# GpSimd rounds the first two units' weights ahead of the constants for later stages

## The chip, the cores and the metric

The kernel runs on one core of a Trainium2 chip. The metric is the device time of one execution in microseconds; the time of the kernel is the median over its runs. A core has TensorE (matrix products into PSUM), VectorE, ScalarE and GpSimd (elementwise work; GpSimd sees only SBUF), and SyncE, which here issues the loads of weights. Each engine works through its own queue in order; semaphores tie the queues together.

## The reference

Two blocks over a sequence of 512 tokens of width 1024, each of two layers, in float32: the first with differential and forgetting attention and a gated feed-forward part, the second with stick-breaking attention, an HGRN2 scan and squared-ReLU parts. Nearly all of the arithmetic is in the products with the weights. The first of them, which this case is about:

```
x = first_block(x, positions, attn_pre_g, w_in, ...)
    for l in range(DEPTH):
        h = rms_norm(x, attn_pre_g[l])
        proj = h @ w_in[l]                 # queries, keys, values, forget logits
        ...                                # attention, w_out, gate, up, down
return second_block(x, ...)
```

## The kernel before

**Products in three parts.** A product of float32 matrices is made from rounded halves: a matrix w is split into w_hi (rounded to fp32r) and w_lo = w - w_hi, and the activations h likewise into h_hi and h_lo; TensorE then adds h_hi w_hi + h_lo w_hi + h_hi w_lo in PSUM. A *unit* is one such product for 128 columns of weights: 8 k-tiles of 128 rows, three matmuls of 128x512 each. Its weights, 512 KB, pass through four engines: SyncE loads them into w_raw (two slots), GpSimd rounds them (w_hi), VectorE subtracts (w_lo), and TensorE multiplies (`products`, L633). A slot is loaded again once VectorE has made the low part (semaphore w_split).

**The opening.** The first four units run side by side, since the activations come tile by tile. Units 0 and 1 go to the banks acc and have their rounded weights in w_hi and w_lo; units 2 and 3 (`extra_unit`, banks po and tp) have theirs in ex_hi and ex_lo, which lie in the buffers mid_hi and mid_lo, by which names the trace shows them. `side_by_side` writes the order of TensorE: per k-tile first three matmuls of unit 0 and three of unit 1, then three of unit 2 (three k-tiles behind) and three of unit 3 (four behind), with a sum over squares (aux, L646) in between. Its queue is fixed, so it stands still at the first matmul whose operand is missing.

**VectorE in the opening** goes, in this order: h_lo of tile 0; w_lo of slots 0 and 1 (L1170); h_lo 1, a sum of squares (L1156), h_lo 2, h_lo 3, a sum, h_lo 4; mid_lo of slot 0 (L1165); h_lo 5, a sum, h_lo 6; mid_lo of slot 1; h_lo 7, a sum; then constants for the layers (L1183 to L1224), among them a reduction over the identity matrix (L1192), and the loop over layers. ScalarE makes h_hi (L1735) and squares (L1738, which wait for VectorE's sums), then the norm (L1743) once TensorE has added the squares.

**GpSimd in the opening** fills and shapes constants: `memset`s, then `affine_select`s for the identity (ident), the causal row (mask_row) and the rotation (rotT); four for the decay selector (L551, each waits for the one before); one for the mask (L554) and one for the restart row (L556) of the stick-breaking stage; twice seven for the level masks of the scan (L561, L566). The semaphore pool_consts counts 13 of them. Then come sel_r (L590, the selector rounded), the roundings of the first four units (L576: w_hi of slots 0 and 1, mid_hi of slots 0 and 1), the level and same masks (L595, L596), the forget weights (L604, L607) and the loops over all other units.

Of the kernel before, what the change touches and what calls it, by code (L numbers as in the profile page):

```python
# [24 lines left out]
ALU = mybir.AluOpType  # L25
# [87 lines left out]
HALVES = [64, 32, 16, 8, 4, 2, 1]  # L113
# [55 lines left out]
def two_blocks(nc, x, positions, attn_pre_g, w_in, forget_bias, lam_q1, lam_k1, lam_q2, lam_k2, diff_sub_g,  # L169
# [3 lines left out]
    with ExitStack() as ctx:  # L173
        def sb(name, shape, dt=F32):
            return ctx.enter_context(nc.sbuf_tensor(name, shape, dt))

        def sem(name):
            return ctx.enter_context(nc.semaphore(name))
# [8 lines left out]
        w_raw = sb("w_raw", [P, 2, 8, P])  # L187
        w_hi = sb("w_hi", [P, 2, 8, P], F32R)
# [96 lines left out]
        ex_hi = mid_hi[:, 1].rearrange("p a b -> p (a b)")[:, 2048:4096].rearrange("p (s k c) -> p s k c", s=2, k=8)  # L285
# [22 lines left out]
        w_landed = [sem("w_landed0"), sem("w_landed1")]  # L308
        w_rounded = sem("w_rounded")
        w_split = sem("w_split")  # L310
        unit_done = sem("unit_done")
# [3 lines left out]
        round_turn = sem("round_turn")  # L315
# [3 lines left out]
        pool_consts = sem("pool_consts")  # L319
# [204 lines left out]
        def _(pool):  # L524
# [20 lines left out]
                                    pattern=[[-HD, 2], [-1, ROT_HALF]], channel_multiplier=1).then_inc(pool_consts, 1)  # L545
            nc.gpsimd.affine_select(out=upper, in_=upper, compare_op=ALU.not_equal, fill=1.0, base=0,
                                    pattern=[[-HD, 2], [-1, ROT_HALF]], channel_multiplier=1).then_inc(pool_consts, 1)
            for i, row in enumerate((0, 8, HD + 1, HD + 9)):
                if i:
                    steps.wait()  # L550
                steps(nc.gpsimd.affine_select(out=sel_f, in_=sel_f, compare_op=ALU.not_equal, fill=-1.0, base=-row,  # L551
                                              pattern=[[-2, PAIRS - NDIFF], [0, P]], channel_multiplier=1))
# [14 lines left out]
                                        pattern=[[2 * h, HD // h], [0, h]], channel_multiplier=-1).then_inc(pool_consts, 1)  # L567
            pool.wait_ge(pool_consts, 6 + len(HALVES))

            def round_unit(half, slot, to, done):  # L570

                pool.wait_ge(w_landed[slot], 16 * half + 16)
                if done is not None:
                    pool.wait_ge(unit_done, done)
                pool.sem_inc(round_turn, 1)
                nc.gpsimd.tensor_scalar(to, w_raw[:, slot], 1.0, 1.0, ALU.mult, ALU.mult).then_inc(w_rounded, 1)  # L576

            def round_units(first_half, halves):

                with pool.Fori(0, halves) as i:  # L580
                    for slot in range(2):
                        half = first_half + i
                        round_unit(half, slot, w_hi[:, slot], 2 * half + slot + 1)

            def round_extra(half):

                for slot in range(2):
                    round_unit(half, slot, ex_hi[:, slot], None)

            nc.gpsimd.tensor_scalar(sel_r[:], sel_f, 1.0, 1.0, ALU.mult, ALU.mult)  # L590
            for slot in range(2):
                round_unit(0, slot, w_hi[:, slot], None)
            round_extra(1)
            for b in range(NB):
                nc.gpsimd.tensor_scalar(level_mask[:, :, b * HD:b * HD + HD], level_f, 1.0, 1.0, ALU.mult, ALU.mult)  # L595
                nc.gpsimd.tensor_scalar(same_mask[:, b * P:b * P + P], ident[:], 1.0, 1.0, ALU.mult, ALU.mult)  # L596
            with pool.Fori(0, LAYERS) as l:
                steps.enter(l, 4)

                pool.wait_ge(wf_landed, 16 * l + 16)  # L600
                pool.wait_ge(wf_done, l + 1)
                pool.sem_inc(split_turn, 1)
                for c in (0, 8, HD, HD + 8):
                    steps(nc.gpsimd.tensor_scalar(wf_raw[:, :, c:c + 8], wf_raw[:, :, P - 8:P], 1.0, 1.0, ALU.mult, ALU.mult))  # L604
                steps.wait()
                pool.sem_inc(split_turn, 1)
                nc.gpsimd.tensor_scalar(wf_hi, wf_raw[:], 1.0, 1.0, ALU.mult, ALU.mult).then_inc(wf_rounded, 1)  # L607

                half = l * (U_LAYER // 2)
                round_units(half + 2, U_GU0 // 2 - 1)  # L610
                round_extra(half + U_GU0 // 2 + 1)
                for slot in range(2):
                    round_unit(half + U_GU0 // 2 + 2, slot, w_hi[:, slot], 2 * half + U_GU0 + slot + 3)
                round_units(half + U_GU0 // 2 + 3, (U_LAYER - U_GU0) // 2 - 2)
                round_extra(half + U_LAYER // 2 + 1)
                steps.leave(LAYERS)
            round_units(U2 // 2 + 2, (U_LAST - U2) // 2 - 2)


        @block.tensor  # L620
        def _(pe):
# [362 lines left out]
            def mlp_products(i_mlp, u0, norm, a_n):  # L984
                for kind, c, u in MLP_UNITS:
                    half = (u0 + u) // 2
                    if kind == "up":
                        first = 0
                        if c == 0:
                            h_base, _, added = block2_norm(norm)  # L990
                            run(unit(half, 0, h_hi, h_lo, ready=h_ready, base=h_base))
                            ops = unit(half, 1, h_hi, h_lo)
                            run(ops[:3])
                            sum_squares(added, a_n)
                            run(ops[3:])
                            first = 1
                        with pe.Fori(first, KD // 2) as m:
                            for i in range(2):
                                run(unit(half + m, i, h_hi, h_lo))
                    elif i_mlp == 1 and c == 3:  # L1000
                        for j in range(KD):
                            if j == 0:
                                pe.wait_ge(mid_ready, MID1 + (i_mlp + 1) * (FF2 // P))
                            run(unit(half + j // 2, j % 2, mid_hi[:, c % 2], mid_lo[:, c % 2]))
                            if j >= 1:
                                result_back(j - 1, half)
                        result_back(KD - 1, half)
                    else:
                        with pe.Fori(0, KD // 2) as m:
                            pe.wait_ge(mid_ready, MID1 + i_mlp * (FF2 // P) + 8 * c + 8)  # L1010
                            for i in range(2):
                                run(unit(half + m, i, mid_hi[:, c % 2], mid_lo[:, c % 2]))
# [97 lines left out]
        def _(v):  # L1110
# [77 lines left out]
            COPY(sb_gain[:, 1:2], gains[:, G_SBK:G_SBK + 1])  # L1188

            v.wait_ge(consts_in, 16 * N_CONSTS)  # L1190
            v.wait_ge(pool_consts, 6 + len(HALVES))
            steps(v.reduce_sum(low_row, ident.rearrange("p (a b c) -> p a b c", a=2, b=HD // 8)[:, :, 1], AX_X))  # L1192
            steps(TT(lam_p, lam_in[:, 0:4:2], lam_in[:, 1:4:2], ALU.mult))
            steps.wait()
# [29 lines left out]
                steps(TS(lconst[:, l, 0:1], lconst[:, l, 0:1], -LAM_INIT[l], None, ALU.add))  # L1224

            steps.wait()

            with v.Fori(0, LAYERS) as l:
                steps.enter(l, VEC_STEPS_LAYER)
# [148 lines left out]
                for kind, c, u in FFN_ORDER:  # L1378
                    first, n = FF1_CHUNKS[c]
                    half = half0 + u // 2  # L1380
# [749 lines left out]
```

## Time and profile before

| | us |
|---|---|
| median of 3 runs (lowest to highest) | 2709.44 (2707.68 to 2710.03) |
| the profiled execution, its own time | 2704.35 |
| its span, first to last instruction | 2702.6 |
| TensorE busy (matmuls) | 2606.3 |
| VectorE busy | 1651.4 |
| ScalarE busy | 748.6 |
| GpSimd busy | 456.5 |
| mean granted clock of TensorE | 0.985 |

In the trace PE is TensorE (PEld its loads of weights into the array), DVE VectorE, ACT ScalarE, POOL GpSimd, SP SyncE. An L number is a line of the kernel before. Times in the rows count from the start of the span. The granted clock is 1.00 at 2.4 GHz and 0.50 at 1.2 GHz. A busy share is an average over the whole span; this case turns on its first 50 us, where each row is read by itself.

### The profile page before, as it was taken

How to read it: one execution, taken by the hardware profiler on the slowest of the kernel's cores; microseconds unless marked ns; L12 is line 12 of the kernel's file. 1: busy time of each engine (PE TensorE's matmuls, PEld its weight loads, DVE VectorE, ACT ScalarE, POOL GpSimd, SP SyncE). 2: the span in 40 equal slices, each digit the busy share in tenths (PEclk: the TensorE clock that was granted, in tenths of full speed). 3: DMA queues.
4: the chain of work that ended last, by engine and by line, in shares of the span. 5: the costliest groups of instructions: out<-in, count | busy, mean ns of one | idle time of the engine just before them, and what ended most of it. 6: DMA issues, size and time to landing. Idle time of an engine off the chain costs nothing.

```text
span 2702.6 us, 38398 instructions
## 1 busy us (share of the span) xinstructions
PE 2606.3 (96%) x12250; PEld 2058.9 (76%) x12250; DVE 1651.4 (61%) x2625; ACT 748.6 (28%) x1391; POOL 456.5 (17%) x454
## 2 busy tenths in 40 slices
PE   8999899999899989999899989999999999999999
PEld 5776688887577668888766658888888887788887
DVE  6754666454775566645567776544458888564452
ACT  3333232120333333212145541100025555210000
POOL 4111111112111111212201101111211111112111
PEclk9999999999899999999989999999999999999999
DMA  3221233333122123333312113333332221233333
GB/s 110 55 63 53 76 90 100 94 97 99 48 62 63 55 70 98 96 94 101 93 40 63 54 32 93 101 94 95 99 94 63 63 62 47 78 94 101 93 101 94
DMA packets 417270, 214.80 MB, mean 79 GB/s; under 512 B 6819, under 2 KB 416014, under 8 KB 417166
## 3 DMA queue, kind: packets, MB, share of 16 engines
q1 hardware_dynamic: 416144, 212.89, 27.3%
q8 instruction: 59, 0.97, 0.2%
q10 hardware_dynamic: 1022, 0.58, 0.1%
q14 instruction: 45, 0.37, 0.0%
HBM read 211.34 MB, written 2.10 MB: 79 GB/s over the span
## 4 chain that ended last, share of the span: by engine, by line
PE 84%; DVE 7%; ACT 4%; issue 3%; POOL 1%; DVEq 0%; ACTq 0%; POOLq 0%
PE acc L633 71%; PE sc L740 2%; PE sc L1051 1%; PE tp L633 1%; PE tp L763 1%; PE po L786 1%; PE po L633 1%; ACT scratch L1916 1%; ACT scratch L1914 1%; DVE scratch L1440 1%; PE aux L646 1%; PE tp L902 1%; DVE xT L1359 1%; DVE w_lo L1170 1%; PE po L773 0%
## 5 line engine op out<-in xcount | busy, mean ns | idle before, releaser
L633 PE MATMUL acc<-h_hi,w_hi 128*128 128x512 f32 x1968 | 811.0, 412 | 31.0 <-DVE h_lo L1148 24.4
L576 POOL TENSOR_SCALAR w_hi<-w_raw 128x1024 fp32r<-128x1024 f32 x390 | 418.7, 1074 | 2200.4 <-PE acc L633 2130.3
L633 PE MATMUL acc<-h_lo,w_hi 128*128 128x512 f32 x1968 | 775.0, 394 | 0.0
L633 PE MATMUL acc<-h_hi,w_lo 128*128 128x512 f32 x1968 | 775.0, 394 | 0.0
L1170 DVE TENSOR_TENSOR w_lo<-w_raw,w_hi 128x1024 fp32r<-128x1024 f32 x390 | 477.6, 1225 | 76.3 <-POOL w_hi L576 76.2
L633 PEld LDWEIGHTS acc<-h_hi,w_hi 128*128 128x128 f32 x1968 | 373.2, 190 | 142.6 <-issue 40.4
L633 PE MATMUL acc<-mid_hi,w_hi 128*128 128x512 f32 x1120 | 440.4, 393 | 7.3 <-DVE mid_lo L1701 3.2
L633 PE MATMUL acc<-mid_lo,w_hi 128*128 128x512 f32 x1120 | 440.0, 393 | 0.0
L633 PE MATMUL acc<-mid_hi,w_lo 128*128 128x512 f32 x1120 | 438.2, 391 | 0.0
L633 PEld LDWEIGHTS acc<-h_lo,w_hi 128*128 128x128 f32 x1968 | 373.8, 190 | 80.5 <-issue 10.6
L633 PEld LDWEIGHTS acc<-h_hi,w_lo 128*128 128x128 f32 x1968 | 372.8, 189 | 81.6 <-issue 1.4
L633 PEld LDWEIGHTS acc<-mid_hi,w_hi 128*128 128x128 f32 x1120 | 211.0, 188 | 55.6 <-DVE w_lo L1170 4.6
L633 PEld LDWEIGHTS acc<-mid_lo,w_hi 128*128 128x128 f32 x1120 | 211.4, 189 | 45.2 <-issue 2.4
L633 PEld LDWEIGHTS acc<-mid_hi,w_lo 128*128 128x128 f32 x1120 | 211.2, 189 | 44.3 <-issue 0.8
L1513 DVE TENSOR_TENSOR xT<-xT,acc 128x512 f32 (+1 forms) x80 | 55.0, 688 | 201.7 <-PE acc L633 201.7
L1977 ACT ACTIVATE mid_hi<-scratch 128x512 f32 x64 | 40.5, 633 | 471.9 <-DVE scratch L1552 471.9
L1549 DVE TENSOR_TENSOR scratch<-acc,rstd 128x512 f32<-128x512 f32 x64 | 44.3, 692 | 130.5 <-PE acc L633 122.0
L1295 DVE CUSTOM_DVE_ANT_0 scratch<-sc,mask_row 128x128 f32<-128x128 f32 (+3 forms) x128 | 62.4, 487 | 80.8 <-PE sc L740 41.3
L1827 ACT ACTIVATE scratch<-scratch,stat 128x128 f32<-128x128 f32 (+3 forms) x128 | 72.0, 563 | 134.7 <-DVE stat L1295 134.7
L1885 ACT ACTIVATE mid_hi<-scratch 128x512 f32 x44 | 27.8, 632 | 202.9 <-DVE scratch L1400 202.9
L1738 ACT ACTIVATE scratch<-yT 128x512 f32 x32 | 20.2, 632 | 208.7 <-DVE yT L1368 137.4
L1393 DVE TENSOR_TENSOR scratch<-acc,rstd 128x512 f32<-128x512 f32 x42 | 29.0, 691 | 76.4 <-PE acc L633 76.4
(316 smaller groups left out, 2665.1 us busy)
## 6 DMA issues: line engine op xcount, KB each, us to landing
w_raw<-in_mlp_w_dram SPq DMA_DIRECT2D x128, 512.0 KB, 4.1
w_raw<-in_w_in_dram SPq DMA_DIRECT2D x48, 512.0 KB, 3.9
w_raw<-in_w_gate_dram SPq DMA_DIRECT2D x44, 512.0 KB, 3.7
w_raw<-in_w_up_dram SPq DMA_DIRECT2D x44, 512.0 KB, 3.7
w_raw<-in_w_down_dram SPq DMA_DIRECT2D x32, 512.0 KB, 4.1
w_raw<-in_hg_w_in_dram SPq DMA_DIRECT2D x32, 512.0 KB, 4.0
w_raw<-in_sb_w_qkv_dram SPq DMA_DIRECT2D x24, 512.0 KB, 3.8
w_raw<-in_w_out_dram SPq DMA_DIRECT2D x16, 512.0 KB, 4.1
```

The costliest lines, as they stand in the source:

```text
L576: nc.gpsimd.tensor_scalar(to, w_raw[:, slot], 1.0, 1.0, ALU.mult, ALU.mult).then_inc(w_rounded, 1)
L633: mm = pe.matmul(bank[:], w[:, k], r[:, k], start=(k == 0 and i == 0), stop=(k == k_tiles - 1 and i == 2))
L646: pe.matmul(aux[:], ones[:, 0:P], pair_sum[q % 2], start=(q == 0), stop=last).then_inc(aux_done if last else square_summed, 1)
L740: mm = pe.matmul(sc[m][:, 0:n], qT[p % 2][r, t * P:t * P + P], kT[p % 2][r, 0:n], start=True, stop=(p < NDIFF))
L1170: TT(w_lo[:, slot], w_raw[:, slot], w_hi[:, slot].bitcast(F32), ALU.subtract).then_inc(w_split, 1)
L1295: v.tensor_tensor_reduce(prob[k % 4][:, 0:n], sc[k % 2][:, 0:n], mask_row[:, S - n:S], 1.0, BIG, ALU.add, ALU.min, stat[:, k % 4:k % 4 + 1 ...
L1393: TT(up, banks[1][:], rstd[:], ALU.mult).then_inc(evacuated[1], 1)
L1513: TT(dst, dst, acc[slot][:], ALU.add).then_inc(evacuated[slot], 1)
L1549: TT(gate, acc[i][:], rstd[:], ALU.mult).then_inc(evacuated[i], 1)
L1827: ACTV(prob[k % 4][:, 0:n], prob[k % 4][:, 0:n], ACT.Exp, bias=stat[:, k % 4:k % 4 + 1], scale=-1.0, accum_out=stat[:, 4 + k % 4:5 + k % 4 ...
L1885: ACTV(mid_hi[:, c % 2, ds(j, 1)], hid, ACT.Copy).then_inc(mid_hi_ready, 1)
L1977: ACTV(mid_hi[:, c % 2, ds(2 * m + i, 1)], hid, ACT.Copy).then_inc(mid_hi_ready, 1)
```

## The change

GpSimd makes the two w_hi roundings right behind the three constants that the opening itself needs, ahead of the selects for the decay selector and the later masks. The two mid_hi roundings come behind those selects, and sel_r behind them. VectorE waits for one count of pool_consts ahead of its reduction over the identity, and for all 13 ahead of the loop over layers. The functions `round_unit`, `round_units` and `round_extra` move up in the text, unchanged.

```
             nc.gpsimd.affine_select(out=upper, in_=upper, compare_op=ALU.not_equal, fill=1.0, base=0,
                                     pattern=[[-HD, 2], [-1, ROT_HALF]], channel_multiplier=1).then_inc(pool_consts, 1)
+            def round_unit(half, slot, to, done):
...
+            for slot in range(2):
+                round_unit(0, slot, w_hi[:, slot], None)
             for i, row in enumerate((0, 8, HD + 1, HD + 9)):
...
             pool.wait_ge(pool_consts, 6 + len(HALVES))
...
+            round_extra(1)
             nc.gpsimd.tensor_scalar(sel_r[:], sel_f, 1.0, 1.0, ALU.mult, ALU.mult)
-            for slot in range(2):
-                round_unit(0, slot, w_hi[:, slot], None)
-            round_extra(1)
             for b in range(NB):
...
             v.wait_ge(consts_in, 16 * N_CONSTS)
-            v.wait_ge(pool_consts, 6 + len(HALVES))
+            v.wait_ge(pool_consts, 1)
             steps(v.reduce_sum(low_row, ident.rearrange("p (a b c) -> p a b c", a=2, b=HD // 8)[:, :, 1], AX_X))
...
             steps.wait()
+            v.wait_ge(pool_consts, 6 + len(HALVES))
 
             with v.Fori(0, LAYERS) as l:
```

GpSimd's queue in the opening, before: from the last select that the opening needs (rotT) to the roundings and the first mask. Here mid_hi holds the extra units' weights, and scratch the selector and level masks in the making.

```order
L546 AFFINE_SELECT rotT<-rotT 128x2x8
L551 AFFINE_SELECT scratch<-scratch 128x512
L551 AFFINE_SELECT scratch<-scratch 128x512 [waits pool_step] x3
L554 AFFINE_SELECT sb_mask<-sb_mask 128x128
L556 AFFINE_SELECT sb_restart<-sb_restart 128x512
L561 AFFINE_SELECT scratch<-scratch 128x64 x7
L566 AFFINE_SELECT scratch<-scratch 128x64 [waits pool_step]
L566 AFFINE_SELECT scratch<-scratch 128x64 x6
L590 TENSOR_SCALAR sel_r<-scratch 128x512 [waits pool_consts]
L576 TENSOR_SCALAR w_hi<-w_raw 128x1024 [waits w_landed0]
L576 TENSOR_SCALAR w_hi<-w_raw 128x1024 [waits w_landed1]
L576 TENSOR_SCALAR mid_hi<-w_raw 128x1024 [waits w_landed0]
```

The same stretch of GpSimd's queue in the changed kernel, with that kernel's line numbers (L554 is the rounding there, L573 to L588 the selects):

```order
L546 AFFINE_SELECT rotT<-rotT 128x2x8
L554 TENSOR_SCALAR w_hi<-w_raw 128x1024 [waits w_landed0]
L554 TENSOR_SCALAR w_hi<-w_raw 128x1024 [waits w_landed1]
L573 AFFINE_SELECT scratch<-scratch 128x512
L573 AFFINE_SELECT scratch<-scratch 128x512 [waits pool_step] x3
L576 AFFINE_SELECT sb_mask<-sb_mask 128x128
L578 AFFINE_SELECT sb_restart<-sb_restart 128x512
L583 AFFINE_SELECT scratch<-scratch 128x64 x7
L588 AFFINE_SELECT scratch<-scratch 128x64 [waits pool_step]
L588 AFFINE_SELECT scratch<-scratch 128x64 x6
L554 TENSOR_SCALAR mid_hi<-w_raw 128x1024 [waits pool_consts,w_landed0]
L554 TENSOR_SCALAR mid_hi<-w_raw 128x1024 [waits w_landed1]
```

Both w_hi roundings moved ahead of the 20 selects; both mid_hi roundings, which followed w_hi directly, now stand behind the selects, and the wait for pool_consts with them. VectorE's order is the same in both kernels; its part beside these selects and roundings:

```order
L1148 SCALAR_TENSOR_TENSOR h_lo<-xT,gains,h_hi 128x512 [waits gains_ready,h_hi_ready]
L1170 TENSOR_TENSOR w_lo<-w_raw,w_hi 128x1024 [waits w_rounded] x2
L1148 SCALAR_TENSOR_TENSOR h_lo<-xT,gains,h_hi 128x512 [waits h_hi_ready]
L1156 TENSOR_TENSOR scratch<-scratch 128x512 [waits square_ready]
L1148 SCALAR_TENSOR_TENSOR h_lo<-xT,gains,h_hi 128x512 [waits h_hi_ready] x2
L1156 TENSOR_TENSOR scratch<-scratch 128x512 [waits square_ready]
L1148 SCALAR_TENSOR_TENSOR h_lo<-xT,gains,h_hi 128x512 [waits h_hi_ready]
L1165 TENSOR_TENSOR mid_lo<-w_raw,mid_hi 128x1024 [waits w_rounded]
```

Nothing moved here; each w_rounded in these rows is a rounding of GpSimd whose place in GpSimd's queue changed.

## Rows read from the trace of the kernel before

**Rows 1.** The page, chain that ended last: shares of the span by engine.

```profile
PE 84%; DVE 7%; ACT 4%; issue 3%; POOL 1%; DVEq 0%; ACTq 0%; POOLq 0%
```

**Rows 2.** Chain of waits, 0 to 60 us: start us, us, what ran.

```profile
13.28 1.02 POOL w_hi L576
14.33 2.06 DVE w_lo L1170
16.51 5.48 PE acc L633 x12
```

**Rows 3.** First weight loads: durations, first and last start; then each one's time to landing.

```profile
L458 SPq DMA_DIRECT2D w_raw<-in_w_in_dram x2: 410/724/1037, 3.1 to 3.9; - x2
...
w_raw<-in_w_in_dram SPq DMA_DIRECT2D x1, 512.0 KB, 7.5
...
w_raw<-in_w_in_dram SPq DMA_DIRECT2D x1, 512.0 KB, 10.2
```

**Rows 4.** GpSimd: busy in the selects' stretch; timeline (start us, us, instruction, idle before).

```profile
4.30:12.56 8.26, 7.76 (x21) 1.00 1.03 330
...
4.30 2.97 POOL L551 TENSOR_SCALAR_AFFINE_SELECT scratch<-scratch 128x512 f32<-128x512 f32 x4
...
20.73 1.61 POOL L576 TENSOR_SCALAR mid_hi<-w_raw 128x1024 fp32r<-128x1024 f32 x1 [5.43 <-DMA w_raw<-in_w_in_dram]
```

**Rows 5.** Timeline of VectorE, 12 to 19 us: h_lo, w_lo, sum of squares.

```profile
12.05 0.75 DVE L1148 SCALAR_TENSOR_TENSOR h_lo<-xT,gains,h_hi 128x512 fp32r<-128x512 f32 x1 [1.00 <-ACT h_hi L1735]
...
16.30 1.21 DVE L1170 TENSOR_TENSOR w_lo<-w_raw,w_hi 128x1024 fp32r<-128x1024 f32 x1
...
18.09 0.68 DVE L1156 TENSOR_TENSOR scratch<-scratch 128x512 f32<-128x512 f32 x1
```

**Rows 6.** Timelines of GpSimd and VectorE where they overlap, and GpSimd alone.

```profile
11.90 0.66 POOL L566 TENSOR_SCALAR_AFFINE_SELECT scratch<-scratch 128x64 f32<-128x64 f32 x1
...
24.60 1.52 DVE L1156 TENSOR_TENSOR scratch<-scratch 128x512 f32<-128x512 f32 x1
...
25.56 0.99 POOL L595 TENSOR_SCALAR level_mask<-scratch 128x448 uint8<-128x448 f32 x1
...
26.05 1.04 DVE L1148 SCALAR_TENSOR_TENSOR h_lo<-xT,gains,h_hi 128x512 fp32r<-128x512 f32 x1
...
26.52 0.73 POOL L596 TENSOR_SCALAR same_mask<-ident 128x128 uint8<-128x128 f32 x1
...
30.36 0.29 POOL L596 TENSOR_SCALAR same_mask<-ident 128x128 uint8<-128x128 f32 x1
...
30.62 0.56 POOL L595 TENSOR_SCALAR level_mask<-scratch 128x448 uint8<-128x448 f32 x1
```

**Rows 7.** Timeline: mid_lo on VectorE and the extra units' first matmuls.

```profile
22.81 1.21 DVE L1165 TENSOR_TENSOR mid_lo<-w_raw,mid_hi 128x1024 fp32r<-128x1024 f32 x1
...
25.54 0.39 PE L633 MATMUL po<-h_hi,mid_hi 128*128 128x512 f32 x1
...
27.01 1.30 DVE L1165 TENSOR_TENSOR mid_lo<-w_raw,mid_hi 128x1024 fp32r<-128x1024 f32 x1
...
29.16 0.39 PE L633 MATMUL tp<-h_hi,mid_hi 128*128 128x512 f32 x1
```

**Rows 8.** Windows: us, busy PE, PEld, DVE, ACT, POOL, clock, DMA; a TensorE timeline row.

```profile
10.80:15.10 4.30, 0.00 (x0) 0.00 (x0) 1.78 (x3) 3.31 (x6) 4.21 (x8) 1.00 0.83 221
15.30:21.90 6.60, 5.39 (x13) 4.20 (x14) 5.95 (x8) 2.80 (x5) 1.17 (x2) 0.50 0.64 176
...
65.24 0.70 PE L740 MATMUL sc<-scratch 64*128 64x512 f32 x2 [2.49 <-DVE stat L1295]
...
66.40:69.70 3.30, 3.30 (x10) 2.82 (x11) 3.07 (x9) 1.36 (x3) 0.00 (x0) 0.50 0.00 0
```

**Rows 9.** Timelines of ScalarE and GpSimd: who waits for TensorE in the opening.

```profile
37.25 0.69 ACT L1743 ACTIVATE scratch<-aux,eps_col 128x512 f32<-128x512 f32 x1 [9.32 <-PE aux L646]
...
43.57 1.05 POOL L576 TENSOR_SCALAR w_hi<-w_raw 128x1024 fp32r<-128x1024 f32 x1 [9.69 <-PE po L633]
```

More of the change, by code:

```diff
@@ L547, in _, with round_unit, round_units, round_extra @@
                                     pattern=[[-HD, 2], [-1, ROT_HALF]], channel_multiplier=1).then_inc(pool_consts, 1)
+            def round_unit(half, slot, to, done):
+                pool.wait_ge(w_landed[slot], 16 * half + 16)
+                if done is not None:
+                    pool.wait_ge(unit_done, done)
+                pool.sem_inc(round_turn, 1)
+                nc.gpsimd.tensor_scalar(to, w_raw[:, slot], 1.0, 1.0, ALU.mult, ALU.mult).then_inc(w_rounded, 1)
+            def round_units(first_half, halves):
+                with pool.Fori(0, halves) as i:
+                    for slot in range(2):
+                        half = first_half + i
+                        round_unit(half, slot, w_hi[:, slot], 2 * half + slot + 1)
+            def round_extra(half):
+                for slot in range(2):
+                    round_unit(half, slot, ex_hi[:, slot], None)
+            for slot in range(2):
+                round_unit(0, slot, w_hi[:, slot], None)
             for i, row in enumerate((0, 8, HD + 1, HD + 9)):
@@ L568, in _ @@
             pool.wait_ge(pool_consts, 6 + len(HALVES))
[L570 to L588, printed above, removed]
+            round_extra(1)
             nc.gpsimd.tensor_scalar(sel_r[:], sel_f, 1.0, 1.0, ALU.mult, ALU.mult)
-            for slot in range(2):
-                round_unit(0, slot, w_hi[:, slot], None)
-            round_extra(1)
             for b in range(NB):
@@ L1190, in _ @@
             v.wait_ge(consts_in, 16 * N_CONSTS)
-            v.wait_ge(pool_consts, 6 + len(HALVES))
+            v.wait_ge(pool_consts, 1)
             steps(v.reduce_sum(low_row, ident.rearrange("p (a b c) -> p a b c", a=2, b=HD // 8)[:, :, 1], AX_X))
@@ L1226, in _ @@
             steps.wait()
+            v.wait_ge(pool_consts, 6 + len(HALVES))
             with v.Fori(0, LAYERS) as l:
```

## Prediction

> **What bounds the kernel now.** I read the chain of waits first, then the opening on each engine in order of time, then the windows with TensorE's clock. TensorE holds most of the chain [rows 1], so only what moves the start or the pace of its matmuls counts. The change touches the opening alone: there the chain runs from GpSimd's first rounding (w_hi) over VectorE's low part (w_lo, 2.06 us) into the first product at 16.51 [rows 2]. Behind it the others wait for TensorE: ScalarE's norm at 37.25 waited 9.32 us for its sum, GpSimd's next rounding at 43.57 waited 9.69 us for its units [rows 9]. A shift of TensorE's four side-by-side units is therefore a shift of everything behind them. These units are fed in a fixed order on each engine: the two extra units (banks po and tp) start at 25.54 and 29.16 [rows 7], each once VectorE has made its mid_lo, which needs GpSimd's mid_hi.
>
> **What moves.** On GpSimd the two w_hi roundings go ahead of 20 affine selects (4+1+1+7+7), and the mid_hi roundings, which stood right behind w_hi, now stand behind all 20. sel_r goes behind mid_hi. No instruction is added, none removed. VectorE's wait for the masks splits: its reduction over ident waits for one count, the layer loop for all 13.
>
> *The start.* GpSimd blocks on the landing of w_raw, since its queue is in order. The two loads were issued at 3.1 and 3.9 and landed 7.5 and 10.2 us later, at 10.6 and 14.1 [rows 3]. I allow 0.15 us from landing to start. So w_hi, 1.02 us each [rows 2], runs 10.8 to 11.8 and 14.25 to 15.3 (both back to back from 13.28 before). VectorE is free for w_lo once h_lo of tile 0 is done, 12.05 + 0.75 = 12.80; without a rounding beside it w_lo takes 1.21 [rows 5] instead of 2.06, and ends near 13.95. The first product starts 0.12 behind it, as before (14.33 + 2.06 = 16.39, start 16.51): 14.07, which is 2.44 us earlier.
>
> *The price.* The 20 selects took 8.26 us, 4.30 to 12.56 [rows 4] (the x21 of the row counts the end of rotT too), in a stretch in which VectorE mostly copied out of PSUM. Now they start at 15.25, and mid_hi, started at 20.73 before, comes after them: not before 15.25 + 8.26 + 0.1 = 23.6. That is the floor. Above it stands what VectorE does to them: from 15.3 to 22.5 it runs w_lo of slot 1 (1.21), four h_lo (0.74) and two sums of squares (0.68) [rows 5], all with two inputs in SBUF. The rows of the masks show how such pairs go [rows 6]: the sum at 24.60 lay beside GpSimd's rounding and took 1.52 instead of 0.68; level_mask at 25.56 took 0.99, against about 0.55 alone; h_lo at 26.05 took 1.04, against 0.74; same_mask at 26.52 took 0.73, against 0.29. They take turns, each waits until the other has read. The nearest rows for a 128x512 select are these level_mask rows (128x448), so I let one of them delay VectorE by 0.4 us, and let a VectorE instruction hold any select until it is done. One row speaks against a lock in one direction: the last select of L566 (128x64, 0.66) was running when h_lo of tile 0 began at 12.05, and h_lo took 0.75, no longer than free. So small selects delay VectorE by nothing.
>
> Stepped through with these numbers, and 0.64 us and a wait for the one before for each 128x512 select (four took 2.97): select 0 from 15.25, w_lo 15.7 to 16.9, select 1 to 17.35, h_lo 1 to 17.93, select 2 to 18.45, sum to 18.9, select 3 to 19.4, h_lo 2 to 19.9, sb_mask 20.1, sb_restart 20.7, h_lo 3 to 21.25, sum 21.9, h_lo 4 to 22.55; by then 3 of the 14 small selects are done. The other four of L561 end at 24.4 and the seven of L566 (2.24 us) at 26.6. mid_hi of slot 0 runs 26.7 to 27.75, that of slot 1 to 28.75. VectorE waits for the first from 22.55, and mid_lo then meets the second rounding as w_lo did before: 2.06, so 27.8 to 29.85. The po unit starts at 29.95 instead of 25.54: +4.4. The tp unit needs mid_lo of slot 1, which before ended 4.3 us after that of slot 0 (22.81 + 1.21 = 24.02, 27.01 + 1.30 = 28.31 [rows 7], with masks beside it as now), so at 34.1; TensorE would want it at 29.95 + 3.62 = 33.6 (29.16 - 25.54). That is +5.0 at full clock. The floor, no contention from the selects at all: mid_hi 23.6, mid_lo beside the second rounding until 26.7, po at 26.85 (+1.3), tp up to +1.9.
>
> The Trainium skill (SBUF — State Buffer, "Who interferes with whom") says that a VectorE instruction with two SBUF inputs contends with a GpSimd instruction that reads SBUF, and that whichever issues second blocks until the first is done. The masks' rows agree; h_lo at 12.05 does not. By that rule the small selects would hold VectorE too, and the result would lie a little above mine; by the h_lo row alone it would be the floor.
>
> *The clock.* TensorE has done its six products per k-tile up to k = 3 before it reaches po. They need h_lo 3, at 21.25, so they end between 23 and 27, and TensorE then stands still for 3 to 6 us. The windows [rows 8] show what such a stop does: after a stretch of 4.3 us without a product the grant was 0.50 for 15.3 to 21.9, with 5.4 us of matmuls in it, a loss of 2.7; and a wait of 2.5 us ahead of 65.24 was followed by 0.50 over 66.4 to 69.7, a loss of 1.65. 0.50 is the 1.2 GHz level, 1.00 the 2.4 GHz one. I take the mean, 2.2. The slow stretch that the kernel has now at 16.5 costs nothing afterwards, since TensorE waits for po anyway, so this is no double count. While slow, TensorE reaches tp later than 34.1, which hides the 0.5 us wait: 4.4 + 2.2 = +6.6 us.
>
> *What lies beside other work.* sel_r, the masks and the forget weights follow mid_hi on GpSimd in either order; VectorE takes the forget weights only behind ScalarE's norm. VectorE's own constants come behind its last h_lo, and shift with mid_lo as TensorE's units do; ScalarE's norm waited 9.32 us for TensorE's sum [rows 9], so it still waits for TensorE and not for them, and comes near 37.25 + 6.6 = 43.9. GpSimd waited 9.69 us for TensorE's units before the next w_hi, and has that much room for the masks. I price all of it at nothing; should GpSimd be the later one there, each us of it would show as a wait of VectorE for the forget weights. The early release of VectorE's reduction brings nothing: it stands behind mid_lo in its queue.
>
> **The sum.** Profiled execution 2704.35 + 6.6 = 2711.0. The median of the runs is 2709.44, 5.1 above it; the term is the same there: 2716.0.
>
> **Rivals.**
> 1. *TensorE keeps its clock over the wait.* +5.0, 2714.4. For it: the drop at 15.2 followed a fully idle 4.3 us, and here the products of k = 2 and 3 may end late. Against it: 2.5 us sufficed ahead of 65.24. Chance 0.13.
> 2. *Selects and VectorE do not hinder each other.* Then only the 8.26 us count: +1.3 to +1.9, and TensorE at 1.2 GHz ends k = 3 at about 26.9, so there is no stop. 2711.1. For it: h_lo at 12.05. Against it: the masks' rows. Chance 0.22.
> 3. *Not slower: the head start survives.* TensorE's 2.44 us count if mid_lo of slot 0 is there at 25.54 - 2.44 = 23.1. That asks for mid_hi at 20.0, so for the selects to start by 11.6 after both roundings, and slot 1's weights landed by 10.4, 3.7 us sooner than in this trace. The weights queue behind the input, and a landing could be quicker in unprofiled runs; nothing in the rows shows it that early. -2.4, 2707.0. Chance 0.08.
> 4. *The selects hold VectorE at every step, and the clock stays at 1.2 GHz past two such stretches:* +8 to +10, about 2718.5. Chance 0.07.
>
> **How the numbers follow.** The forecast has 0.50 and 2716.0, by itself 2714.2 to 2718. The range takes in rival 2 and leaves out rival 3: 2708.5 to 2719. What a measurement can tell from no change is 0.2%, 5.4 us: slower begins at 2714.9, faster at 2704.0. Slower: 0.82 of the forecast, 0.4 of rival 1 and all of rival 4, 0.41 + 0.05 + 0.07 = 0.53. Faster is only a scatter below rival 3: 0.03. The rest, 0.44, is the same.
>
> **What would show it.** In the trace after: w_hi at 10.8 and 14.2 with a gap between; the first product near 14.1; selects of 0.64 stretched to about 1 beside VectorE; mid_hi at 26.7 (23.6 if rival 2 holds); VectorE idle for about 5 us ahead of mid_lo, with GpSimd named; po at 29.95; a granted clock of 0.50 behind it; ScalarE's norm at 43.9. A po start before 25.5 would make the prediction wrong at its root, one near 27 would make it wrong in size, and a full clock at 30 would take 1.6 us off.

## The result, and the profile after

The changed kernel takes 2715.67 us (median of 22 runs) against 2709.32 us for the kernel before (22 runs): the ratio is 1.0025, with a 95% interval of 1.0019 to 1.0031. It is slower by 6.35 us, where 6.6 were forecast; the interval of the ratio is 5.1 to 8.4 us in time, so it holds both numbers and can't tell them apart. The profiled execution took 2716.41 us, its span is 2714.7 us.

The chain of waits of the changed kernel (start us, us, what ran) no longer goes from one GpSimd rounding into the products as in [rows 2]. It runs through the selects into mid_hi and mid_lo:

```profile
21.39 3.55 POOL scratch L583 x7
...
25.00 2.25 POOL scratch L588 x7
...
27.45 1.06 POOL mid_hi L554
28.54 2.06 DVE mid_lo L1165
30.64 1.65 PE po L633 x3
```

The timeline of GpSimd after, to be held against [rows 4] (in the changed kernel L554 is the rounding, L573 to L588 are the selects):

```profile
11.06 1.05 POOL L554 TENSOR_SCALAR w_hi<-w_raw 128x1024 fp32r<-128x1024 f32 x1 [6.69 <-DMA w_raw<-in_w_in_dram]
13.44 1.46 POOL L554 TENSOR_SCALAR w_hi<-w_raw 128x1024 fp32r<-128x1024 f32 x1 [1.33 <-DMA w_raw<-in_w_in_dram]
14.86 5.26 POOL L573 TENSOR_SCALAR_AFFINE_SELECT scratch<-scratch 128x512 f32<-128x512 f32 x4
...
27.45 2.06 POOL L554 TENSOR_SCALAR mid_hi<-w_raw 128x1024 fp32r<-128x1024 f32 x2 [0.22 <-POOL scratch L588]
```

The engine waited for both landings, as stepped through. The four large selects, which took 2.97 us before, take 5.26 beside VectorE. VectorE after, against [rows 5, 7]:

```profile
13.24 0.75 DVE L1148 SCALAR_TENSOR_TENSOR h_lo<-xT,gains,h_hi 128x512 fp32r<-128x512 f32 x1 [1.11 <-ACT h_hi L1736]
...
13.91 2.06 DVE L1170 TENSOR_TENSOR w_lo<-w_raw,w_hi 128x1024 fp32r<-128x1024 f32 x1
...
15.89 1.65 DVE L1170 TENSOR_TENSOR w_lo<-w_raw,w_hi 128x1024 fp32r<-128x1024 f32 x1
...
17.47 1.12 DVE L1148 SCALAR_TENSOR_TENSOR h_lo<-xT,gains,h_hi 128x512 fp32r<-128x512 f32 x1
...
28.54 2.05 DVE L1165 TENSOR_TENSOR mid_lo<-w_raw,mid_hi 128x1024 fp32r<-128x1024 f32 x1 [5.30 <-POOL mid_hi L554]
```

VectorE stands for 5.30 us with GpSimd's mid_hi named. TensorE and ScalarE after, against [rows 2, 7, 9]:

```profile
16.11 0.79 PE L633 MATMUL acc<-h_hi,w_hi 128*128 128x512 f32 x1 [4.33 <-DVE w_lo L1170]
...
30.64 0.79 PE L633 MATMUL po<-h_hi,mid_hi 128*128 128x512 f32 x1 [5.59 <-DVE mid_lo L1165]
...
36.19 0.39 PE L633 MATMUL tp<-h_hi,mid_hi 128*128 128x512 f32 x1
...
44.27 0.69 ACT L1744 ACTIVATE scratch<-aux,eps_col 128x512 f32<-128x512 f32 x1 [9.91 <-PE aux L646]
```

And the windows (us, busy PE, PEld, DVE, ACT, POOL, clock, DMA): TensorE falls back to 1.2 GHz within its wait, which the kernel before did not do here. Of the 6.7 us at 0.50, the first 2.8 still lie in the wait, and matmuls run at the lower clock for 3.9.

```profile
20.90:27.60 6.70, 4.15 (x17) 2.74 (x15) 2.30 (x3) 3.52 (x7) 6.41 (x16) 1.00 0.16 50
27.80:34.50 6.70, 3.86 (x7) 2.45 (x8) 5.96 (x5) 1.77 (x3) 6.70 (x7) 0.50 0.28 79
34.60:60.00 25.40, 25.37 (x106) 18.93 (x105) 17.70 (x41) 6.41 (x9) 7.71 (x12) 1.00 0.15 42
```

The input reached the two profiled executions at different times: h_lo 0 starts at 12.05 before and at 13.24 after. So I measure from there, and call the time from the start of h_lo 0 to the start of ScalarE's norm "the opening". The columns are starts behind the start of h_lo 0; "forecast" is the stepped time of the prediction less 12.05 (norm: with the clock term).

| | before | forecast | after | after - before |
|---|---|---|---|---|
| first product (acc) | 4.46 | 2.02 | 2.87 | -1.59 |
| po | 13.49 | 17.90 | 17.40 | +3.91 |
| tp | 17.11 | 22.0 | 22.95 | +5.84 |
| norm (the opening) | 25.20 | 31.9 | 31.03 | +5.83 |

The opening is 5.8 us longer; the medians differ by 6.35. The two profiled executions differ by 12.1 us of span: 7.0 up to the norm, 1.2 of it the later input, and the other 5.1 behind it, where nothing was changed. The mean clock of the two is 0.985 and 0.981. Runs of the kernel before alone spread over 2704.2 to 2711.1, so a single pair shows such differences, and the median carries the result.

### The profile page after: what moved, and what is told of

Its sections match the earlier page's. It is cut to its first block, busy times and chain, and to the rows that moved or that the text cites. A ratio compares the mean times of both kernels' runs of the same rounds, so it can differ in the third digit from the quotient of the medians.

```text
span 2714.7 us, 38399 instructions
## 1 busy us (share of the span) xinstructions
PE 2613.8 (96%) x12250; PEld 2062.3 (76%) x12250; DVE 1653.0 (61%) x2625; ACT 749.0 (28%) x1391; POOL 463.4 (17%) x454
## 4 chain that ended last, share of the span: by engine, by line
PE 83%; DVE 8%; ACT 4%; issue 4%; POOL 1%; DMA 0%; DVEq 0%; SPq 0%; ACTq 0%; POOLq 0%
PE acc L633 70%; PE sc L740 2%; PE sc L1051 2%; PE tp L633 1%; PE tp L763 1%; PE po L633 1%; PE po L786 1%; ACT scratch L1917 1%; ACT scratch L1915 1%; DVE scratch L1441 1%; PE tp L902 1%; PE aux L646 1%; DVE w_lo L1170 1%; DVE scratch L1296 0%; DVE xT L1360 0%
## 5 line engine op out<-in xcount | busy, mean ns | idle before, releaser
L554 POOL TENSOR_SCALAR w_hi<-w_raw 128x1024 fp32r<-128x1024 f32 x390 | 420.5, 1078 | 2213.2 <-PE acc L633 2126.3
```

## Experiments

All kernels ran against the kernel before on the same chip, and their ratios are to it. The ratio has an uncertainty of about 0.0009 with 11 runs (2.4 us), so the ratios tell these kernels apart only where they are far apart, and elsewhere I go by the openings. Each opening is one trace, and that has a limit too: the stretch at 1.2 GHz over the first products lay from 16.1 to 19.5 us in e1, and from 15.3 to 21.9 before [rows 8]. A difference of about 1 us between two openings is not sure by itself. Summary (us; po and opening behind the start of h_lo 0):

| | po | opening | ratio (95%) |
|---|---|---|---|
| before | 13.5 | 25.2 | |
| after | 17.4 | 31.0 | 1.0025 (1.0019 to 1.0031) |
| e1 mid_hi ahead of all selects | 11.2 | 24.0 | 1.0006 (0.9997 to 1.0015) |
| e2 VectorE's wait split alone | 13.6 | 25.3 | 1.0005 (0.9996 to 1.0014) |
| e3 seven selects fewer ahead of mid_hi | 15.0 | 26.8 | 1.0016 (1.0007 to 1.0025) |
| e4 fills for selects | 12.7 | 25.0 | 0.9997 (0.9988 to 1.0007) |
| e5 TensorE busy in its wait | 17.4 | 29.8 | one run |
| e6 interleaved | 13.5 | 25.2 | 1.0003 (0.9994 to 1.0013) |
| e7 e6 with matmuls ahead | 11.9 | 24.3 | 0.9993 (0.9984 to 1.0002) |
| e8 before with matmuls ahead | 12.8 | 25.6 | 0.9996 (0.9987 to 1.0005) |
| e9 both w_hi, then seven selects | 11.6 | 23.5 | 0.9998 (0.9989 to 1.0007) |
| e10 e9 with matmuls ahead | 10.4 | 23.2 | 0.9998 (0.9990 to 1.0007) |
| e11 mid_hi behind the masks too | 21.0 | 34.2 | 1.0033 (1.0020 to 1.0046) |

**e1: undo the part that was blamed.**

```
             for slot in range(2):
                 round_unit(0, slot, w_hi[:, slot], None)
+            round_extra(1)
             for i, row in enumerate((0, 8, HD + 1, HD + 9)):
...
-            round_extra(1)
             nc.gpsimd.tensor_scalar(sel_r[:], sel_f, 1.0, 1.0, ALU.mult, ALU.mult)
```

> The changed kernel with the two mid_hi roundings moved back to right behind w_hi, so that all 20 selects follow all four roundings. The opening is measured from the start of h_lo 0 on VectorE to the start of ScalarE's norm: 25.2 us before, 31.0 us after. My theory (the loss is that mid_hi stands behind the selects): mid_hi starts when its weights land, po starts 1 to 2 us earlier than before, the opening is 23.5 to 25.2 us, and the time is 2707 to 2710, if the forget weights, now last on GpSimd, are not too late for VectorE. Rival A (it is the selects beside VectorE's two-input work that cost, wherever mid_hi stands): the opening stays above 28 us. Rival B (the later stages and their clock make the 6 us): the time stays near 2715 though the opening is short.

The opening is 24.0 us, 7.0 less than after, with the same 20 selects beside VectorE. Rivals A and B fall: with mid_hi in its old place the loss is gone. The opening is 1.2 us shorter than before (some of it may be the shorter slow stretch just named), and yet the kernel is not faster. In its trace VectorE's low part of the forget weights waits, as the condition in the expectation said:

```profile
43.03 1.98 DVE L1285 TENSOR_TENSOR mid_hi<-wf_raw,mid_hi 128x1024 fp32r<-128x1024 f32 x1 [3.13 <-POOL mid_hi L607]
```

Selects, masks and forget weights are now all late on GpSimd. The first attention scores (sc, L740) start 40.5 us behind h_lo 0, 40.1 before: the gain is given back.

**e2: the wait of VectorE alone.**

```
-            v.wait_ge(pool_consts, 6 + len(HALVES))
+            v.wait_ge(pool_consts, 1)
             steps(v.reduce_sum(low_row, ident.rearrange("p (a b c) -> p a b c", a=2, b=HD // 8)[:, :, 1], AX_X))
...
             steps.wait()
+            v.wait_ge(pool_consts, 6 + len(HALVES))
```

> The kernel before with VectorE's wait split alone (one count ahead of the reduction, 13 ahead of the loop over layers). My theory: nothing, since the count is complete long before VectorE comes there; 2709 +- 1.5, opening 25.2 us. Rival: the early release or the extra wait moves VectorE's constants by over 0.5 us, or moves the time by over 2 us.

Opening 25.3 us, ratio within its uncertainty of 1. This part does nothing that can be measured.

**e3 and e11: less and more work ahead of mid_hi.** e3 puts `round_extra(1)` between the two rows of seven selects; e11 puts it behind the loop over the masks:

```
             for b in range(NB):
                 nc.gpsimd.tensor_scalar(level_mask[:, :, b * HD:b * HD + HD], level_f, 1.0, 1.0, ALU.mult, ALU.mult)
                 nc.gpsimd.tensor_scalar(same_mask[:, b * P:b * P + P], ident[:], 1.0, 1.0, ALU.mult, ALU.mult)
+            round_extra(1)
```

> The changed kernel with mid_hi between the two rows of seven small selects: half a dose, 7 small selects (2.4 us with their wait) fewer ahead of it. My theory: mid_hi, po and the norm come 2.2 to 2.5 us earlier than in the changed kernel (opening 28.3 to 28.9 us without a change of the clock), time 2712.5 to 2714. If the clock no longer drops in the shorter wait of TensorE (3.3 instead of 5.6 us), another 1 to 2 us. Rival A (contention alone): the opening stays at 30 to 31 us. Rival B: the time does not follow the opening.

> The changed kernel with mid_hi also behind sel_r and the eight masks, some 3.7 us more of GpSimd's work ahead of it (0.5 + 4 x 0.53 + 4 x 0.27 us alone). My theory (each us of work ahead of mid_hi is a us of the end once TensorE waits): po 3.7 to 4 us later than in the changed kernel (21.1 to 21.4 us behind h_lo 0), opening 34 to 35 us, less than the whole 3.7 since the masks no longer lie beside VectorE behind mid_lo; time 2718 to 2720 on the scale where before is 2709.3 (ratio 1.0033 to 1.0040). Rival (the time does not follow the opening but the clock of later stages): ratio within 0.0005 of the changed kernel's 1.0025.

po moves by -2.4 us in e3 and by +3.6 in e11 against after, about the work that was moved. The opening in e3 falls by 4.2, more than 2.4. TensorE's wait is shorter and the clock stays up over it and behind it, the extra gain that the expectation named.

```profile
22.90:27.50 4.60, 2.90 (x13) 2.04 (x11) 2.03 (x2) 1.59 (x3) 4.60 (x7) 1.00 0.01 2
27.60:40.00 12.40, 12.40 (x49) 9.19 (x50) 11.44 (x24) 2.37 (x4) 12.12 (x21) 1.00 0.32 87
```

Not all of the extra 1.8 us need be the clock, which e5 below puts at 1.2. In e3 small selects and not masks lie beside the second mid_lo, which took 1.25 us (1.57 after) and ended 3.1 us behind the first (4.2 after):

```profile
29.41 1.25 DVE L1165 TENSOR_TENSOR mid_lo<-w_raw,mid_hi 128x1024 fp32r<-128x1024 f32 x1
```

In e11 the opening is 3.2 us longer than after and the ratio is 1.0033. Its interval reaches down to 1.0020, so the ratio alone does not exclude the rival; the opening agrees with my theory. e3's ratio, 1.0016, is above what its opening of +1.6 us gives (1.0006, just below its interval); what the difference is stays open.

**e4: GpSimd only writes.** Fills stand for the selects, 128x512 and 128x128. The kernel leaves out the shapes of the selector and the masks, so its results are not those of the others, and only its times are read:

```
-                steps(nc.gpsimd.affine_select(out=sel_f, in_=sel_f, compare_op=ALU.not_equal, fill=-1.0, base=-row,
-                                              pattern=[[-2, PAIRS - NDIFF], [0, P]], channel_multiplier=1))
+                steps(nc.gpsimd.memset(sel_f, 0.0))
...
+                steps.wait()
+                steps(nc.gpsimd.memset(level_f[:, 0:2], 1.0))
```

> The changed kernel with a fill in place of each of the 20 selects: the same tiles for the large ones, 128x128 for the small ones with a wait for the one before, so that GpSimd writes for about as long (some 7.5 to 8 us) but reads nothing from SBUF. It leaves out the shape of the selector and masks. Theory 1 (GpSimd and VectorE take turns only where both read): the fills take 0.52 (128x512) and 0.20 us beside VectorE's work as alone, w_lo of slot 1 and h_lo take 1.21 and 0.74, mid_hi starts 7.5 to 8.5 us behind the end of w_hi, and the opening is 28 to 29.5 us. Theory 2 (any work of GpSimd beside VectorE's is held): fills of over 1 us, h_lo of 1.1, mid_hi over 11 us behind w_hi, opening about 31.

The rows of the fills and of VectorE are those of theory 1. Timelines of GpSimd and VectorE in e4 (L1165 is w_lo there):

```profile
14.90 2.27 POOL L573 MEMSET scratch<- 128x512 f32 x4
...
17.73 1.78 POOL L580 MEMSET scratch<- 128x128 f32 x7
...
21.57 2.07 POOL L554 TENSOR_SCALAR mid_hi<-w_raw 128x1024 fp32r<-128x1024 f32 x2 [0.22 <-POOL scratch L584]
...
15.00 1.23 DVE L1165 TENSOR_TENSOR w_lo<-w_raw,w_hi 128x1024 fp32r<-128x1024 f32 x1 [0.95 <-POOL w_hi L554]
16.14 0.75 DVE L1143 SCALAR_TENSOR_TENSOR h_lo<-xT,gains,h_hi 128x512 fp32r<-128x512 f32 x1
```

Four fills take 2.27 us beside w_lo and h_lo, which take 1.23 and 0.75, as alone. The same place in the changed kernel reads 5.26, 1.65 and 1.12. I had expected an opening of 28 to 29.5 us; it is 25.0, since mid_hi started 6.7 us behind the end of w_hi and not 7.5 to 8.5 (I had counted the small ones too long), and since TensorE then hardly waited for po. So e4 is more than a removal of contention. From the first select or fill to mid_hi it is 12.6 us after and 6.7 us in e4. The selects took 8.3 from the first to the next instruction before [rows 4], so by this estimate 1.7 us of the 5.9 are shorter work and 4.2 are contention.

**e5: the clock by itself.** Matmuls that serve nothing fill TensorE's wait:

```
+                        if k == 3 and lag == 3 and fill:
+                            for _ in range(22):
+                                pe.matmul(po[:], w_hi[:, 0, 0], h_hi[:, 0], start=True, stop=True)
```

> The changed kernel with 22 matmuls that serve nothing (128x512, into bank po, overwritten by the extra unit) in TensorE's wait ahead of po, in both layers. In layer 0 they fill 5.0 of its 5.6 idle us; in layer 1, where TensorE does not wait there, they add up to 5 us, so only the opening is read. Theory 1 (the drop of the clock costs on top of the wait): the granted clock stays 1.00 through po, and the opening is 1 to 2 us shorter than in the changed kernel, 29 to 30 us, with tp then waiting for mid_lo. Theory 2 (the slow stretch is covered by the wait of tp): clock 1.00, opening still 30.6 to 31.2 us.

```profile
24.80:30.40 5.60, 5.08 (x23) 3.88 (x21) 2.09 (x2) 0.00 (x0) 5.38 (x10) 1.00 0.01 1
30.40:34.50 4.10, 3.87 (x14) 2.56 (x14) 4.10 (x5) 1.77 (x3) 4.10 (x5) 1.00 0.48 128
```

The grant stays 1.00, po starts at the same 17.4 us, and the opening is 29.8 us: 1.2 less. That is theory 1, and the size of the clock's part: the start and GpSimd's order are as in the changed kernel, up to po. The tp unit now starts right behind mid_lo of slot 1 (21.6 us behind h_lo 0), and can't start sooner by the clock alone.

**e6 and e9: keep the head start, leave mid_hi early.** e6 puts w_hi of slot 0 between the two rows of seven and w_hi of slot 1 behind them. e9 puts both between the rows; in both kernels mid_hi comes right behind the selects and the w_hi roundings. The new lines of e9 (its two w_hi lines ahead of the selects are gone):

```
+            for slot in range(2):
+                round_unit(0, slot, w_hi[:, slot], None)
             steps.wait()
             for i, h in enumerate(HALVES):
...
+            round_extra(1)
             pool.wait_ge(pool_consts, 6 + len(HALVES))
```

> The head start without its price: 13 of the 20 selects run in the wait for the first landing, then w_hi of slot 0, the last seven in the wait for the second, then w_hi of slot 1 and both mid_hi. My theory: the first product 1.5 to 2.4 us earlier against h_lo 0 than before, unit 1 by 1.35 us, everything behind by 1 to 1.4 us: opening 23.8 to 24.3 us, time 2707.5 to 2708.5. Rival (the start is bound by the landings and by VectorE, not by GpSimd's order): opening within 0.3 us of 25.2, time 2709.

e6 gained nothing: my step for small selects was wrong. Seven of them took 3.67 us beside VectorE instead of 2.23, and w_hi of slot 1, whose weights had landed at 12.9, started at 15.61:

```profile
11.96 3.67 POOL L587 TENSOR_SCALAR_AFFINE_SELECT scratch<-scratch 128x64 f32<-128x64 f32 x7
15.61 1.04 POOL L554 TENSOR_SCALAR w_hi<-w_raw 128x1024 fp32r<-128x1024 f32 x1
```

> 13 selects in the wait for the first landing, then both w_hi, the last seven selects, both mid_hi. In the interleaved order of e6 VectorE held the small selects so that w_hi of slot 1 came 2.5 us behind its landing. My theory: here w_hi of slot 1 starts within 0.5 us of its landing (or of h_lo 0), the first product 2.0 us behind the start of h_lo 0 and unit 1 some 1.5 us earlier than in e6, opening 23.5 to 24.3 us as in e1, and unlike in e1 the forget weights are in time, so the first scores come 1 to 1.5 us earlier than before too: 38.6 to 39.2 us behind h_lo 0 (40.1 before). Time 1 to 1.5 us under before. Rival (VectorE bounds unit 1 and mid_lo): opening over 24.8 us.

In e9 w_hi of slot 1 starts 0.2 us behind its landing, the opening is 23.5 us and the first scores come at 38.4 (40.1 before). The first product is at 2.9 and not 2.0: w_hi of slot 1 and h_lo 0 started together, and h_lo took 1.57 instead of 0.75.

```profile
12.85 1.05 POOL L554 TENSOR_SCALAR w_hi<-w_raw 128x1024 fp32r<-128x1024 f32 x1 [1.17 <-DMA w_raw<-in_w_in_dram]
...
12.86 1.57 DVE L1148 SCALAR_TENSOR_TENSOR h_lo<-xT,gains,h_hi 128x512 fp32r<-128x512 f32 x1 [1.11 <-ACT h_hi L1736]
```

**e7, e8 and e10: the clock ahead of the first product.** Behind the last transpose of the input, four (e8: six) matmuls of ones into a free bank:

```
             pe.transpose(po[:, 0:G_ROWS], grow[0:G_ROWS, :], ident[0:G_ROWS, 0:G_ROWS]).then_inc(pre_pe, 1)
+            for _ in range(4):
+                pe.matmul(acc[1][:], ones[:, 0:P], ones[:], start=True, stop=True)
```

> The interleaved order (e6) with four matmuls of ones into the bank of unit 1 between the transposes and the first product, which fill 3.4 us of TensorE's wait. Theory 1 (the clock at the first products is worth time once the operands come earlier): granted clock 1.00 at the first product, po 2.5 to 3 us earlier against h_lo 0 than before, opening 22.2 to 22.8 us, time 2706 to 2707. Theory 2 (VectorE and the landings bound the opening): clock 1.00 but po at most 1.5 us earlier, opening about 24 us.

> The kernel before with six such matmuls ahead of its first product, nothing else. Theory 1: clock 1.00 from 16.5 us on, mid_lo then bounds: po 1.4 us and tp 0.8 us earlier, opening 24.0 to 24.5 us, time 2708 to 2708.6. Theory 2 (the slow stretch costs its full 2.7 us): opening 22.5 us, time 2706.7. Theory 3 (it costs nothing, or the added matmuls delay the first product): opening 25.2 us or more.

> e9 with the four matmuls of ones ahead of the first product. My theory: granted clock 1.00 there, opening 22.8 to 23.5 us, time 2 to 2.5 us under before and thus faster than both kernels. Rival: mid_lo bounds it, opening as in e9 to 0.3 us.

In all three the grant is 1.00 from the first product through po and tp, where it was 0.50 from 15.3 to 21.9 us before, from 15.9 to 22.7 in e6 and from 13.8 to 20.6 in e9. Over the same order without them po comes 1.6 us (e7) and 1.2 us (e10) earlier, and the opening is 0.9 and 0.2 us shorter. In e10 the tp unit waits for mid_lo, as its rival said. e7 comes within 0.3 us of its theory 2, that VectorE and the landings bound the opening: po is 1.6 us earlier than before (at most 1.5 there) and the opening is 24.3 (24 there). e8, with 25.6, has the number of its theory 3, but not for the added matmuls: TensorE still waited 1.35 us for w_lo. GpSimd's w_hi began 1.9 us behind h_lo 0 instead of 1.2, which covers the gain; counted from w_hi, po is 1.5 us and the norm 0.4 us earlier than before. None of the three can be told from the kernel before by its time. The best opening, 2 us shorter (e10), has a ratio of 0.9998 (0.9990 to 1.0007), so I have no version that is shown to beat both. e1, e6 and e9 do beat the changed kernel: their intervals end at 1.0015, 1.0013 and 1.0007, and its begins at 1.0019.

## Why the prediction was right

*The mechanism* was the one forecast: mid_hi behind the selects, VectorE and then TensorE waiting for it. e1 removes it with nothing else, e3 and e11 change it in steps. The sizes agree in part by luck, as follows.

*The start.* Forecast -2.44 us for the first product, measured -1.6. I had both roundings free of VectorE. Slot 1 landed at 13.26 and not 14.1, so its rounding lay beside h_lo 0 (1.46 us) and held w_lo of slot 0 (2.06 instead of 1.21). This term does not enter the sum, since TensorE waits for po in any case.

*The selects.* Forecast 11.45 us from the first to mid_hi (15.25 to 26.7), measured 12.6 (14.86 to 27.45). Rival 2, no hindrance, is refuted by the selects' rows and by e4. The miss lies in the four large selects, 4.15 us in the steps (15.25 to 19.4) and 5.26 measured. I had let the first of them run ahead of w_lo; it met w_lo of slot 0, which was late, and took 1.61 us instead of 0.64:

```profile
14.86 1.61 POOL L573 TENSOR_SCALAR_AFFINE_SELECT scratch<-scratch 128x512 f32<-128x512 f32 x1
```

The seven small ones of L583 were right in sum, 3.7 us in the steps (20.7 to 24.4) and 3.57 measured. po came +4.4 forecast, +3.9 measured, against +1.3 at the floor. That it came out below the forecast, though the selects took 1.1 us longer, is luck: slot 1's weights landed nearly together with h_lo 0 and not 2 us behind it, so that the selects began 1.6 us behind h_lo 0 where the steps had 3.2. The two errors point in opposite directions.

*mid_lo.* Forecast 2.06 beside the second rounding and 4.3 us from the one end to the other; measured 2.05 and 4.16 (30.59 to 34.75). At full clock (e5) the opening is 4.6 us longer than before, forecast 5.0.

*The clock.* The drop came (27.8 to 34.5 at 0.50). Its price was somewhat too high: 6.6 with the drop and 5.0 without it make 1.6 us, and e5 measures 1.2 (31.0 to 29.8). Together the opening is 5.8 us longer where 6.6 were forecast; the median moved by 6.35. That this lies nearer to 6.6 than the opening does says nothing, since the interval is 5.1 to 8.4 us.

*The rivals.* Rival 1 (clock stays up) is what e3 and e5 look like, not the changed kernel. Rival 3's condition, slot 1 landed by 10.4, is met in none of the traces (12.7 to 14.1). Rival 4 had the selects hold VectorE at every step and the clock down past two stretches; large selects did hold it (h_lo 1.12), small ones did not, and one stretch of the clock was added.

The Trainium skill (SBUF — State Buffer, "Who interferes with whom") has VectorE's instructions with two SBUF inputs contend with GpSimd instructions that read SBUF, not with those that only write it, and calls their shared ports an exclusive lock. The trace agrees in most rows: w_hi of slot 1 held h_lo for 0.8 us in e9, small selects were held in e6, and fills, which read nothing, met nobody in e4. My exception to the lock remains as measured: small selects did not delay VectorE (w_lo 1.25 beside them in e6), and a large select of 0.64 us held an h_lo for 0.37 only. There the measurement decides.

## What to carry to other kernels

Work put ahead in an in-order queue takes its own wait with it: here two roundings brought forward blocked GpSimd on their loads for 8 us, and everything that had run in that time moved in front of the next thing that was urgent. Before moving an instruction, list what stood between its old and its new place and ask who waits for the work behind. And put constants for later stages where the engine waits for a load anyway, if the other engine that reads SBUF is then reading from PSUM: the 20 selects took 8.3 us there, and 12.6 beside VectorE's work with two SBUF inputs. What such an order gains here is seen in the openings alone (e9), not in the time of the kernel.

## What the runs showed of the hardware

GpSimd's selects (which read SBUF) and VectorE's instructions with two SBUF inputs stretch each other, from 2.97 to 5.26 us for four 128x512 selects and from 0.75 to 1.12 for an h_lo; seven selects of 128x64 were stretched from 2.23 to 3.67 (e6) and delayed VectorE by next to nothing; GpSimd fills of 128x512 beside the same VectorE work take 0.53 us and delay nothing (e4). In a wait of TensorE of 5.6 us the granted clock fell to 1.2 GHz and stayed there for 6.7 us, 3.9 of them with matmuls; matmuls whose results nobody uses, put into that wait, kept it at 2.4 GHz (e5).
